# Attention: one 128-partition copy out of PSUM per group, and a DMA that brings its upper half down for the sum

### Which function is being tuned?

```python
def forgetting_attention(x, w_in, b_f, w_out):      # 16 heads of 64
    proj = jnp.einsum("bsd,de->bse", x, w_in)
    q, k, v, gate = jnp.split(proj[..., :4 * ATTN_WIDTH], 4, axis=-1)
    ...
        s = jnp.einsum("bhqd,bhkd->bhqk", q[:, :, q0:q1], k[:, :, :q1]).astype(jnp.float32)
        s = s + cum[:, :, q0:q1, None] - cum[:, :, None, :q1]
        p = jax.nn.softmax(jnp.where(causal, s, -jnp.inf), axis=-1)
        outs.append(jnp.einsum("bhqk,bhkd->bhqd", p.astype(v.dtype), v[:, :, :q1]))
    o = jnp.concatenate(outs, axis=2).transpose(0, 2, 1, 3).reshape(B, S, ATTN_WIDTH)
    return jnp.einsum("bse,ed->bsd", o * jax.nn.silu(gate), w_out)
```

### Which lines change?

A group's result is copied by one ScalarE instruction into an `att` of 128 partitions. A DMA on SyncE's queue (`fold`) brings partitions 64 to 127 into one of four `low_sum` slots on the lower partitions, and GpSimd's add waits for it. The last four groups keep the two copies. SyncE issues the first four folds ahead of the loop, and fold n + 4 ahead of the store of group n.

```diff
+    FOLDS = 4
+    def moves(n):
+        return n + max(n - (ALL - LAG), 0)
-        low_sum = a.sb("low_sum", [HEAD_DIM, 2, GW])
+        low_sum = a.sb("low_sum", [HEAD_DIM, FOLDS, GW])
-        att = a.sb("att", [HEAD_DIM, AR, GW])
+        att = a.sb("att", [P, AR, GW])
...
+            def fold(n):
+                sp.wait_ge(moved, moves(n + 1))
+                wait(sp, summed, n - FOLDS + 1)
+                sp.dma_start(low_sum[:, n % FOLDS, :], att[HEAD_DIM:P, n % AR, :]).then_inc(folded[n % FOLDS], 16)
...
             pa["stored"](sp, pa["last"] + 1)
+            for n in range(LAG):
+                fold(n)
             for n in range(ALL):
...
                 if n % HG == HG - 1 and n + 1 < ALL:
                     load_scale(n // HG + 1)
+                if n + LAG < ALL - LAG:
+                    fold(n + LAG)
                 store_y(n)
...
             def add_halves(n):
-                pool.wait_ge(moved, 2 * n + 2)
-                nc.gpsimd.tensor_tensor(att[:, n % AR, :], att[:, n % AR, :], low_sum[:, n % 2, :], ALU.add)\
+                pool.wait_ge(moved, moves(n + 1))
+                if n < ALL - LAG:
+                    pool.wait_ge(folded[n % FOLDS], 16 * (n // FOLDS + 1))
+                high_ = att[0:HEAD_DIM, n % AR, :]
+                nc.gpsimd.tensor_tensor(high_, high_, low_sum[:, n % FOLDS, :], ALU.add)\
                     .then_inc(summed, 1)
...
-                    wait(pe, moved, 2 * (it * GROUPS + g - 1))
+                    wait(pe, moved, moves(it * GROUPS + g - 1))
...
-                wait(act, summed, n - 1)
                 wait(act, gated, 2 * (n - AR + 1))
-                nc.scalar.activation(att[:, n % AR, :], ops[b][0:HEAD_DIM, 0, :], ACT.Copy).then_inc(moved, 1)
-                nc.scalar.activation(low_sum[:, b, :], ops[b][HEAD_DIM:P, 0, :], ACT.Copy).then_inc(moved, 1)
+                if n < ALL - LAG:
+                    nc.scalar.activation(att[:, n % AR, :], ops[b][:, 0, :], ACT.Copy).then_inc(moved, 1)
+                else:
+                    wait(act, summed, n - FOLDS + 1)
+                    nc.scalar.activation(att[0:HEAD_DIM, n % AR, :], ops[b][0:HEAD_DIM, 0, :], ACT.Copy).then_inc(moved, 1)
+                    nc.scalar.activation(low_sum[:, n % FOLDS, :], ops[b][HEAD_DIM:P, 0, :], ACT.Copy).then_inc(moved, 1)
```

More of the change, by code:

```diff
@@ L607, in attend @@
         rden_rows = a.sb("rden_rows", [2 * HG, 2, P])
-        a.sb("free", [P, 5 * P])
+        a.sb("free", [P, P])
         mask = a.sb("mask", [P, BANK])
@@ L645, in attend @@
         moved = a.sem("moved")
+        folded = [a.sem(f"folded{i}") for i in range(FOLDS)]
         summed = a.sem("summed")
@@ L780, in finish @@
                 wait(pool, y_ready, n)
-                nc.gpsimd.tensor_tensor(yh[:, b, :], att[:, n % AR, :], gate[:, n % 4, :], ALU.mult).then_inc(gated, 1)
-                nc.gpsimd.tensor_tensor(y[:, :], att[:, n % AR, :], gate[:, n % 4, :], ALU.mult).then_inc(gated, 1)
+                nc.gpsimd.tensor_tensor(yh[:, b, :], att[0:HEAD_DIM, n % AR, :], gate[:, n % 4, :], ALU.mult).then_inc(gated, 1)
+                nc.gpsimd.tensor_tensor(y[:, :], att[0:HEAD_DIM, n % AR, :], gate[:, n % 4, :], ALU.mult).then_inc(gated, 1)
                 wait(pool, gated, 2 * n + 2)
@@ L1005, in finish @@
                 high_, low_ = result(n)
-                nc.vector.tensor_tensor(high_, att[:, n % AR, :], gate[:, n % 4, :], ALU.mult).then_inc(gated, 1)
-                nc.vector.tensor_tensor(y[:, :], att[:, n % AR, :], gate[:, n % 4, :], ALU.mult).then_inc(gated, 1)
+                nc.vector.tensor_tensor(high_, att[0:HEAD_DIM, n % AR, :], gate[:, n % 4, :], ALU.mult).then_inc(gated, 1)
+                nc.vector.tensor_tensor(y[:, :], att[0:HEAD_DIM, n % AR, :], gate[:, n % 4, :], ALU.mult).then_inc(gated, 1)
                 dve.wait_ge(gated, 2 * n + 2)
@@ L1049, in attend @@
             "low_out": lambda e: e.wait_ge(low_out, PAIRS * CH),
-            "moved": lambda e: (e.wait_ge(moved, 2 * ALL), e.wait_ge(rden_out, ALL // HG)),
+            "moved": lambda e: (e.wait_ge(moved, moves(ALL)), e.wait_ge(rden_out, ALL // HG)),
             "stored": lambda e, n: [e.wait_ge(y_stored[b], 32 * ((n - b) // 2 + 1)) for b in range(2)],
```

### What did one profiled run look like?

One profiled execution on the slowest core, in us unless ns is written; L12 is line 12 of the kernel. 1 busy time (PEld: TensorE's weight loads), 2 busy tenths in 40 slices (PEclk: granted clock), 3 DMA queues, 4 the chain that ended last, 5 costly groups with the idle time before them and its releaser, 6 DMA issues. The chain is left out here.

```text
span 2414.6 us, 36438 instructions
## 1 busy us (share of the span) xinstructions
PE 2365.7 (98%) x13373; PEld 2031.6 (84%) x13373; DVE 1354.1 (56%) x2772; ACT 1121.3 (46%) x2060; POOL 617.7 (26%) x718
## 2 busy tenths in 40 slices
PE   9999999999999999999999999999999999999998
PEld 7888889998888888888888888878888888887787
DVE  4221211331106888888888888836535565767733
ACT  2111111311116888888888888812014565657300
POOL 0000000000001555545555545516420000000343
PEclk9999999999999999999999999999999999999999
DMA  6443443332234455555445665275533354538762
GB/s 211 139 121 112 116 128 108 118 124 83 84 110 103 110 117 125 136 137 117 112 112 124 137 136 117 78 246 183 187 106 119 119 159 131 148 124 256 243 232 78
DMA packets 221258, 328.77 MB, mean 136 GB/s; under 512 B 17421, under 2 KB 144717, under 8 KB 215261
## 3 DMA queue, kind: packets, MB, share of 16 engines
q1 hardware_dynamic: 220568, 325.91, 47.7%
q0 software_dynamic: 512, 0.53, 0.1%
HBM read 199.89 MB, written 126.48 MB: 135 GB/s over the span
## 5 line engine op out<-in xcount | busy, mean ns | idle before, releaser
L985 DVE TENSOR_TENSOR at_pl<-at_tps,at_ph 128x512 fp32r<-128x512 f32 (+3 forms) x640 | 371.0, 604 | 15.9 <-ACT at_ph L908 15.9
L908 ACT ACTIVATE at_ph<-at_tps 128x512 fp32r<-128x512 f32 (+3 forms) x640 | 318.6, 537 | 125.4 <-PE at_tps L822 117.4
L822 PE MATMUL at_tps<-ident,at_probs 128*128 128x128 f32 x2176 | 340.4, 274 | 8.4 <-DVE at_pl L985 7.1
L380 ACT ACTIVATE pa_stg<-pa_ps 128x512 fp32r<-128x512 f32 (+1 forms) x120 | 71.7, 598 | 575.4 <-PE pa_ps L272 569.5
L842 PE MATMUL at_ops<-at_ph,at_val 128*128 128x256 f32 (+1 forms) x1152 | 315.4, 296 | 0.2 <-DVE at_pl L985 0.2
L898 ACT ACTIVATE at_probs<-at_probs,at_least 128x128 f32<-128x128 f32 (+15 forms) x256 | 308.1, 1204 | 0.0
L272 PE MATMUL pa_ps<-pa_xh,pa_wh 128*128 128x512 f32 x760 | 298.9, 393 | 0.0
L272 PE MATMUL pa_ps<-pa_xh,pa_wl 128*128 128x512 f32 x760 | 297.3, 391 | 0.0
L272 PE MATMUL pa_ps<-pa_xl,pa_wh 128*128 128x512 f32 x760 | 296.9, 391 | 0.0
L842 PE MATMUL at_ops<-at_pl,at_val 128*128 128x256 f32 (+1 forms) x1152 | 295.0, 282 | 0.0
L808 PE MATMUL at_sps<-at_k,at_q 128*128 128x512 f32 (+3 forms) x640 | 277.7, 434 | 9.7 <-DVE at_probs L977 7.2
(11 more groups left out here) (203 smaller groups left out, 4516.0 us busy)
## 6 DMA issues: line engine op xcount, KB each, us to landing
at_q<-q_halves SPq DMA_DIRECT2D x45, 512.0 KB
at_k<-k_halves SPq DMA_DIRECT2D x45, 512.0 KB
q_halves<-pa_stg SPq DMA_DIRECT2D x32, 512.0 KB, 3.8
k_halves<-pa_stg SPq DMA_DIRECT2D x32, 512.0 KB, 3.7
v_halves<-pa_stg SPq DMA_DIRECT2D x32, 512.0 KB, 3.0
y_gated<-re_work SPq DMA_DIRECT2D x32, 512.0 KB, 2.9
at_val<-v_halves SPq DMA_DIRECT2D x15, 1024.0 KB, 17.4
pa_wst<-in_attn_w_in SPq DMA_DIRECT2D x14, 1024.0 KB, 7.2
```

Of the source, the lines that this page charges most:

```text
L380: nc.scalar.activation(out, source(kind, s), func, scale=scale).then_inc(evac_h, 1)
L822: mm = nc.tensor.transpose(tps[c % TB][:, k, :], probs[s % ROWS][:, t0:t0 + P], ident[:, :])
L908: nc.scalar.activation(ph[g % 2][:, j * PB:j * PB + n, i % 2 * P:(i % 2 + 1) * P], tps[c % TB][:, 0:n, :], ACT.Copy).then_inc(high_out, 1)
L985: nc.vector.tensor_tensor(pl[g % 2][at], tps[c % TB][:, 0:n, :], raw(ph[g % 2][at]), ALU.subtract)\
```

### How long did it take before?

| What | Value |
|---|---|
| time, median of three runs | 2414.61 us |
| span of the profiled execution | 2414.6 us |
| TensorE busy over the span | 2365.7 us (98%) |
| ScalarE, VectorE, GpSimd busy over the span | 1121.3, 1354.1, 617.7 us |
| attention stage, by the group copies | 750.9 to 1580.0 us |
| 1000 to 1140 us: TensorE, ScalarE, VectorE, GpSimd busy | 137.79, 117.32, 121.93, 74.08 us |
| the same stretch: granted clock, share of the DMA engines | 1.00, 0.57 |
| one add of halves on GpSimd, median of 128 | 730 ns |
| store of a result, issue to landing, 900 to 1100 us: min, median, max | 2.0, 2.2, 5.1 us |
| head loads issued in 980 to 1130 us, first instruction | 1012.22, 1064.17, 1116.10 us |

### Faster or slower?

The kernel now needs 21.8% more time.

The changed kernel takes 2942.95 us (median of four runs, 2940.88 to 2945.31) against 2415.17 us: a ratio of 1.2179, 95% interval 1.2163 to 1.2195. It is 528 us slower; 160 us had been forecast.

What follows compares the result with a forecast made beforehand. TensorE was taken to set the pace in the attention stage. From the kernel before, 14 head loads x 12 us = 168 us lost and 6 won gave 2577 us; the forecast was 2575 us, range 2525 to 2615.

Steps and rivals of the forecast that it cites:

- The direction: Whole kernel: slower, chance 0.93; within 0.2%, 0.03; faster by over 0.2%, 0.04.
- the steady state: Groups not behind a head load: the fold adds 0.6 us of issue and about 2.2 us of landing, expected hidden.
- a chain with two groups of slack: Copy, sum and gating through six slots: a copy needs the gating of four groups earlier, ending two groups before it.
- The head loads: Fold stuck behind the gate load: ScalarE stands 15 us, TensorE loses about 12; 14 x 12 = 168 us lost.
- The clock: After the stalls behind head loads the clock could fall and make the loss worse; no size or chance given.
- The gain: Attention stage: one of two ScalarE copies per group and the first copy's wait for the sum go; some 6 us won.
- The way to the other side: Queue takes the fold early enough to land before its slot is asked for: about 2406 us; faster by over 0.2%, 0.04.

### Why was the prediction wrong: a closed loop through SyncE's order?

- **The direction held, the size did not.** 2575 us were forecast and 2943 measured. The main cause of the loss is the place of the folds in SyncE's program order: with each fold merely one store earlier in that order, and nothing else changed, the kernel takes 2531.1 us, 412 of the 528 us less; with the folds on GpSimd's queue, and single copy and DMA kept, it takes 2410.2 us.
- **The step that failed: the steady state.** The prediction took the fold's issue of 0.6 us and landing of 2.2 us as added "to a chain with two groups of slack", hidden. Both durations were right (0.54 and 2.33 us measured). It did not ask what the issue of the fold waits for. A fold stands behind the store of the group before, that store waits for GpSimd's finish, and GpSimd finishes only after the sum that needs the fold ahead. Issues 1.83 us, landing 2.33 us and GpSimd's work 3.76 us close to a loop of 7.92 us, in every group and longer where scale transfers stand in it, against the 6.5 us that a group took before. The slack of the ring of slots lies outside this loop. With each head load inside the stage cut to its first 128 columns and first value tile, the changed kernel takes 2733.7 us: 317 us above the kernel before with the same cut, a term that the sum lacked altogether. The issue of the cut loads, 5.6 us each time, is within it.
- **The loop is shown by its dose.** Issuing the fold ahead of the gate load took 0.65 us and the scale transfers out of the loop: the sums came every 7.1 us and the kernel fell by 153 us to 2790.1. Spreading the same loop over two groups, one store earlier, took 412 us away.
- **The head loads: mechanism right, 168 us priced, 209 measured.** The fold was caught behind the stuck gate load as foreseen (12.78 us of issue, then 4.2 us to land). With the loads cut the kernel took 209 us less, 14.9 us for each of 14; 12 had been put down, a wait of 15 us of ScalarE less 3 us that TensorE was to work ahead. That subtraction does not apply where the loop and not TensorE sets the pace: between two sums 27.34 us passed with the full load and 13.44 with the cut one, 13.9 less, of which 11.85 lie between store and fold and 2.0 in the landing. That 168 and 209 lie so near is in part luck: the loop that the stops stand on was not foreseen, and with the folds one store earlier, where the loop is spread over two groups, the whole loss is 116 us.
- **The clock was named and priced at nothing.** Where TensorE does set the pace again, with the fold one store earlier, ScalarE stopped for 8.2 us per head load. At the one looked at, TensorE worked on for 4.2 us, near the 3 assumed, and stood for 5.7. Then it ran at a granted clock of 0.50, the lower of its two levels (1.2 GHz), for some 6 us. The 8 groups took 7.96 us more than before: 5.35 of more idle time and 2.61 of slower matmuls. The prediction said that the clock could fall after the stalls and put no number to it.
- **The gain: 6 us forecast, not seen in the changed kernel.** With the folds out of SyncE's queue the kernel is 0.22% faster than the one before (5.2 us; interval of the ratio 0.9969 to 0.9988). That agrees, but no working stood behind the 6 us, and this kernel also finishes a group earlier, so the agreement shows little. ScalarE was not what bound the stage: TensorE was busy 137.8 of 140 us before and in that kernel alike.
- **The way to the other side did not open.** It needed "the queue takes the fold early enough". With the folds two stores earlier SyncE's queue still left 51.9 us of copy waits and 2461.4 us; the loss went only with another queue.
- **A rule beside it.** The Trainium skill, "DMA: Bandwidth & Descriptors", section "Anatomy of one DMA — SWDGE (gpsimd) path", says that a wait on a semaphore happens on the sequencer that issues, before dispatch, and not in the DMA engines. This case agrees: a fold whose data had been copied at 1043.22 was issued at 1053.79, 1.83 us after the result store ahead of it, for which the queue had waited. The same page, section "Issuing engines are not separate DMA queues", says that issuing from several engines saves only the issuing sequencer's time, which is usually small beside the DMA itself. Here it is not small: one gate load was 12.78 us in its issue and everything behind it stood. The kernel with the 124 folds on a second queue, and each finish a group earlier, was 51 us faster than the best order tried on one.

### What carries over to other kernels?

Before a small transfer joins an in-order queue, write down what each transfer ahead of it waits for, and follow that back: if it reaches the consumer of the small transfer, the latencies add up to a loop, and its length per turn is the kernel's pace. A bulk load in the same queue held up every small transfer behind it, here for 12 to 14 us, so latency-critical transfers belong on another queue. And a stop of an engine that feeds the bound one costs what the bound engine then stands idle, plus what it loses to a lower clock behind it: here 5.35 and 2.61 us for a stop of 8.2.

### What was not expected of the hardware?

- A PSUM copy by ScalarE of 128 x 256 took 381 ns in the mean, the 64 x 256 copies 0.37 and 0.38 us: the second half of the partitions was free, yet worth only 5 us where ScalarE did not bind.
- A 64 KB fold between partitions of the same core landed in 1.9 us at the least and 2.3 in the median (the tile's own view, kernel after), like a store to memory (2.0 and 2.2). On GpSimd's queue it landed in 9.2 us at most; beside the head load shown it took up to 8.7, while the gate load in SyncE's queue was stuck for 14.04 us.
- With TensorE waiting a third of the time the granted clock in 1000 to 1140 us was 0.79 instead of 1.00. The matmuls that transpose took 295 ns in the mean against 274. TensorE's work in the attention stage grew by it from 813 to 916 us. No run tried the clock apart, but in the changed kernel the loop that sets the pace does not run through TensorE. In the kernel with the folds one store earlier it counts: over the stage TensorE was busy 845 us, 33 more than with the folds on GpSimd's queue, of the 121 us between the two.
